# A hybrid S5 and RG-LRU layer on eight cores: the order of the lag products, the first S5 half step and the six GLU halves

### What does this kernel compute?

```python
h = rmsnorm(x, ln_g)
proj = h @ w_in
u_a, z_a, u_b, z_b, g_a, g_b = jnp.split(proj, cuts, axis=-1)
y_a, s5_new = s5_mixer(u_a, ...)              # complex diagonal scan, then C h + D u
y_a = jax.nn.gelu(y_a)
y_a = y_a * jax.nn.sigmoid(y_a @ w_glu + b_glu)   # the GLU
p_a = (y_a * jax.nn.silu(z_a)) @ w_pa
xc, conv_new = causal_conv(u_b, ...)
y_b, lru_new = rglru(xc, ...)                 # gates r, i, then a real diagonal scan
p_b = (y_b * jax.nn.silu(z_b)) @ w_pb
m = jax.nn.sigmoid(g_a) * p_a + jax.nn.sigmoid(g_b) * p_b
out = x + m @ w_out
```

### What was edited?

In `plan()` the first half step `z` (0, 0) moves ahead of `kv`, and in the front part the GLU halves move: half 0 of the first third goes from the fifth half step to the sixth, half 1 of the first third from the sixth half step to behind it, and half 0 of the second third from behind the sixth half step to the RG-LRU's first period, where VectorE does it after the cast of the second third. The thirds of `zb`, the stage `y` (1, 1) and the stores behind it are reordered around these. `ZCS` moves one `zc` third from the first period to the fourth.

```diff
-ZCS = (0, 2, 1, 1, 1, 2, 2, 2, 0)
-GLU_Z = {(0, 2): (0, 0), (1, 2): (1, 0)}
-GLU_REC = {2: (1, 1), 3: (0, 2), 4: (1, 2)}
+ZCS = (0, 1, 1, 1, 2, 2, 2, 2, 0)
+GLU_Z = {(1, 2): (0, 0)}
+GLU_REC = {1: (0, 1), 2: (1, 1), 3: (0, 2), 4: (1, 2)}
...
     yield "cc", 4, 0
+    yield "z", 0, 0
     yield "kv", 0, 0
-    yield "z", 0, 0
     yield "za", 2, 0
...
     yield "z", 1, 1
-    yield from zb_at("zb", 1, 4)
+    yield from zb_at("zb", 1, 3)
     yield "y", 0, 1
-    yield from zb_at("zb", 4, 5)
+    yield from zb_at("zb", 3, 4)
     yield "z", 0, 2
-    yield from zb_at("zb", 5, 8)
-    yield "glu", 0, 0
-    yield from zb_at("zb", 8, 9)
-    yield "z", 1, 2
+    yield from zb_at("zb", 4, 7)
     yield "y", 1, 1
     yield "shout", 0, 1
-    yield from zb_at("zb", 9, 12)
-    yield "glu", 1, 0
-    yield from zb_at("zb", 12, ZBS)
+    yield from zb_at("zb", 7, 9)
+    yield "z", 1, 2
+    yield from zb_at("zb", 9, 11)
+    yield "glu", 0, 0
+    yield from zb_at("zb", 11, ZBS)
     if who == "act":
-        yield "glu", 0, 1
+        yield "glu", 1, 0
         yield "ub", 0, 0
         yield "y", 0, 2
         yield "ub", 0, 1
     else:
         yield "ub", 0, 0
         yield "ub", 0, 1
-        yield "glu", 0, 1
+        yield "glu", 1, 0
         yield "y", 0, 2
...
-            elif stage == "glu" and (k, u) == (0, 1):
+            elif stage == "glu" and (k, u) == (1, 0):
                 glu(k, u)
...
                 tap(0, 0)
                 tap(0, 1)
-                if k in GLU_REC:
+                if k in GLU_REC and k > 1:
                     glu(*GLU_REC[k])
...
                 tap(1, 2)
                 cast(1)
+                if k == 1:
+                    glu(*GLU_REC[k])
                 tap(2, 0)
```

### What does the profiler show before the change?

How to read it: one execution, slowest core, us unless ns; L and a number is a source line. 1 busy time by engine, 2 the same in 40 slices (tenths; PEclk the granted TensorE clock), 3 DMA queues, 4 the chain that set the end, 5 groups by cost and what they waited for, 6 DMA issues and landing times.

```text
span 616.0 us, 10440 instructions; the slowest of 8 cores (611.4 to 616.0 us)
## 1 busy us (share of the span) xinstructions
PE 528.7 (86%) x3737; PEld 334.1 (54%) x3744; DVE 451.1 (73%) x589; ACT 321.7 (52%) x409; POOL 66.8 (11%) x116
## 2 busy tenths in 40 slices
PE   0268889898929889997999999599999999999994
PEld 0245578565516556554566656256666666655442
DVE  3587983999997668998999999857444444447775
ACT  3698480464305579996999999921111010123342
POOL 4501010020000001110111202101100310000000
PEclk9999995998967999997999999789999999999998
DMA  8977382067114043021131121105712771102884
GB/s 198 293 250 132 80 158 53 1 108 143 18 17 101 12 112 52 1 35 19 18 52 18 22 39 27 17 10 121 179 26 39 107 136 49 36 1 102 296 302 154
DMA packets 26467, 54.44 MB, mean 88 GB/s; under 512 B 3792, under 2 KB 11120, under 8 KB 26416
## 3 DMA queue, kind: packets, MB, share of 16 engines
q0 software_dynamic: 10048, 17.35, 18.7%
q1 hardware_dynamic: 15792, 35.86, 18.6%
q10 hardware_dynamic: 576, 0.56, 0.3%
HBM read 57.43 MB, written 13.14 MB: 115 GB/s over the span
## 4 chain that ended last, share of the span: by engine, by line
PE 54%; DVE 25%; issue 9%; ACT 6%; DMA 4%; SPq 1%; DVEq 0%; ACTq 0%
PE slot L622 21%; PE slot L768 10%; PE slot L758 9%; PE slot L749 5%; DVE R L1232 5%; DMA ybz_w<-x_all 4%; PE slot L656 4%; DVE R L1271 3%; DVE R L1263 2%; PE slot L674 2%; DVE R L1254 2%; DVE R L1188 1%; DVE R L1189 1%; PE slot L725 1%; DVE R L1171 1%
## 5 line engine op out<-in xcount | busy, mean ns | idle before, releaser
L622 PE MATMUL slot<-hT,ring 128*128 128x352 bf16 x1536 | 253.4, 323 | 19.9 <-ACT R L932 7.8
L622 PEld LDWEIGHTS slot<-hT,ring 128*128 128x128 bf16 x1536 | 152.7, 101 | 110.7 <-issue 25.9
L939 ACT ACTIVATE R<-slot 128x704 bf16<-128x704 f32 x24 | 18.2, 757 | 118.4 <-PE slot L622 112.8
L1232 DVE SCALAR_TENSOR_TENSOR R<-slot,fvec,R 128x704 f32<-128x704 f32 (+1 forms) x72 | 68.0, 951 | 13.1 <-ACT R L895 5.0
L758 PE MATMUL slot<-ybz_w,ring 128*128 128x352 bf16 x384 | 61.2, 312 | 0.0
L656 PE MATMUL slot<-hT,ring 128*128 128x356 bf16 (+2 forms) x384 | 60.6, 311 | 0.0
L768 PE MATMUL slot<-R 128*128 128x512 bf16 (+1 forms) x266 | 58.7, 379 | 0.3
L1333 POOL DMA_DIRECT2D ring<-w_in_h x40 | 21.4, 537 | 289.8 <-PE slot L622 162.7
L1291 DVE SCALAR_TENSOR_TENSOR R<-R,slot 128x352 f32<-128x352 bf16 x48 | 22.8, 516 | 40.4 <-PE slot L749 40.4
L656 PEld LDWEIGHTS slot<-hT,ring 128*128 128x128 bf16 x384 | 37.4, 98 | 20.0 <-issue 0.3
L758 PEld LDWEIGHTS slot<-ybz_w,ring 128*128 128x128 bf16 x384 | 37.5, 98 | 19.7
(11 more groups left out here) (181 smaller groups left out, 736.5 us busy)
## 6 DMA issues: line engine op xcount, KB each, us to landing
ring<-w_in_h POOLq DMA_DIRECT2D x40, 256.0 KB, 4.4
R<-x_all SPq DMA_DIRECT2D x17, 512.0 KB, 11.8
y_all<-R SPq DMA_DIRECT2D x9, 512.0 KB, 2.7
ybz_w<-x_all SPq DMA_DIRECT2D x8, 512.0 KB, 14.2
d_u<-R SPq DMA_DIRECT2D x3, 704.0 KB, 5.3
R<-d_u SPq DMA_DIRECT2D x24, 88.0 KB, 3.0
d_y<-R SPq DMA_DIRECT2D x3, 704.0 KB, 4.4
R<-d_y SPq DMA_DIRECT2D x24, 88.0 KB, 3.0
```

Source lines behind the costliest of these rows:

```text
L622: m = e.matmul(out[:, 512 * h:512 * h + HB], lhsT=w[:, kk, :], rhs=hT[:, kk, t0:t0 + HB], start=kk == 0, stop=kk == 7)
L1232: e.scalar_tensor_tensor(out=o, in0=tap_in(("ub", k, v), v, w), scalar=cw[w], in1=o, op0=ALU.mult, op1=ALU.add).then_inc(s_cv, 1)
```

### What were the times without the change?

| | before |
|---|---|
| median of 3 runs | 618.6 us (618.35 to 619.44) |
| the profiled execution: its time | 617.68 us |
| its span (slowest core, number 2) | 616.0 us |
| spans of the 8 cores | 611.4 to 616.0 us |
| TensorE, VectorE, ScalarE busy | 528.7, 451.1, 321.7 us |
| share of the chain that ended last | PE 54%, DVE 25%, issue 9%, ACT 6%, DMA 4% |
| one projection third (16 matmuls) in that chain | 2.39 us |

### What was predicted before the run?

The prediction took VectorE to set the order where the change acts, TensorE's projections filling in around it. Its terms, 2 - 10.4 + 10 + 1.5, gave about +3, taken as +1.6: 620.2 us, range 614.5 to 624.5.

### Faster or slower?

The edit cost 0.96% of the run time.

The kernel with the change took 624.82 us (median of 4 runs, 624.25 to 625.70) where the kernel before took 618.84 beside it: a ratio of 1.0096, with a 95% interval of 1.0080 to 1.0112. It is 6.0 us slower. The prediction had the direction, but said 620.2 us with an upper end of 624.5.

What follows compares the result with a forecast made beforehand.

Steps and rivals of the forecast that it cites:

- The second half step about 2 us later: S5 scan's second half step: TensorE's products for it stand behind the lag products and other work, so about +2 us.
- The front loses two waits, a pre-multiplication and two products: -10.4 us: Before the RG-LRU: VectorE loses waits of 3.71 and 3.30 us, a 1.62 us pre-multiplication, two 0.89 us products; -10.4 us.
- The first period: +10 us: RG-LRU's first period: TensorE's projection waits for the late GLU half's bank; taps start at 248 instead of 238, +10 us.
- The fourth period's extra third: +1.5 us, partly hidden: RG-LRU's fourth period: one projection third more, of 2.4 us, partly hidden, +1.5 us.
- the discount: End of the sum: about +3 taken as +1.6, since TensorE's first-period wait may be shorter than assumed.

### Why was the prediction right in direction and wrong in size?

The main cause of the loss is the GLU half that now sits in the RG-LRU's first period. On one chip the stretch from the RG-LRU's first taps to its first scan grew by 11.4 us (34.4 to 45.8, means of eight cores), more than the 10.3 us that the front won by giving the half away. With TensorE's projection third put ahead of the half in that period (and ScalarE's square root behind both), the stretch was 38.8 us, with the half's work still in it. On the chip of the repeat, with the lag products put back too, it was 39.2. So about 7 of the 11.4 us were the wait for a PSUM bank and TensorE's slow third behind it, and not the work.

The kernel took 6.0 us more where 1.6 was forecast. Step by step, from the first traces of the two kernels (the first pair) and from new traces of both on one other chip (the repeat):

- "The second half step about 2 us later" was right in kind and too small: 4.4 us in the first pair, 3.6 in the repeat. The prediction counted what stands in TensorE's queue ahead of that step, and saw that the lag products would have to wait for VectorE. It did not count their pace: they took 13.6 us instead of 11.8 (means of eight cores in the first pair), because all pairs now run 0.43 us apart where the first ones (ten on core 2) had run at 0.22. With the lag products alone put ahead again, VectorE reached the RG-LRU 4.1 us earlier, and the last scan was 4.4 us earlier: the whole of it lies on the path to the end. The 11 us that VectorE had seemed to win at the start came back as a wait of 12.63 us one half step later.
- "The front loses two waits, a pre-multiplication and two products: -10.4 us" held: 9.9 us in the first pair and 10.3 in the repeat, from the second half step's scan to the first taps. Had TensorE been the limit there, less would have shown.
- "The first period: +10 us" was right in its mechanism and too small: 11.4 us in both. The rule was read from the third period, which already had a GLU half with a late product and a projection third behind it: 9.6 us from the end of the half's first product to the last taps. Here that path took 8.5 us on core 2 (234.17 to 242.66, with a wait of 7.69 us) and 8.9 on the mean of the cores. What the prediction left out lies ahead of the half: 1.8 us of waits, most of them on the four cores where a convolution third took over 3 us instead of 2.37 and the taps behind it waited 2.6 to 2.9 us.
- "The fourth period's extra third: +1.5 us, partly hidden" came to 2.0 us in both pairs, of the 2.39 us that a third takes.
- The step that failed most plainly is the last: from a sum of about +3 the prediction went to +1.6, since TensorE's wait in the first period might be shorter than assumed. The path from product to taps was shorter, but by 0.6 to 0.7 us, and the period as a whole cost 1.4 us more than the sum held for it. A sum from rows was cut by a guess with no row behind it. With the terms as measured in the repeat, 3.6 - 10.3 + 11.4 + 2.0 = 6.7 us (the third period gave 0.3 back), and the time rose by 5.9. The lag products (1.6 us too few), the first period (1.4 too few), the fourth (0.5) and the discount (1.5) make up the difference together.

How much the two costs were worth is shown by taking both away: with the lag products ahead again and the projection third ahead of the half in the first period, the kernel took 615.76 us where the change took 624.12 and the kernel before 618.21 on the same chip. So what is left, the GLU halves half a step later, is worth 2.4 us, although the front alone gains more than 10: the half's work has to be done in the first period after all (4.8 us there, of which 1.9 are the longer wait for a convolution third ahead of the half, and 1.2 more in the second), and the projection third has moved to the fourth (2.0).

TensorE's slow pace is seen in three places of the change: a projection third of 2.55 us took 4.35 after 6.92 us of idling, the lag products came every 0.43 us from the start after 2.91 us of idling, and the convolution third early in the first period took 3.38 us instead of 2.37 after waits of 1.73 and 1.16. The two paces are about a factor of two apart, as the clock's two levels (1.2 and 2.4 GHz) are; the mean granted clock in the core's stretch from 203 to 250 us of the change was 0.85 (0.57 in 203.9 to 211.9), and 1.00 in the answering stretch of the kernel before. The last of these rows is the kernel before in its lag products:

```profile
211.00:245.00 34.00, 29.52 (x264) 19.19 (x262) 24.44 (x28) 29.65 (x37) 2.23 (x4) 1.00 0.33 68
```

```profile
203.00:250.00 47.00, 35.14 (x287) 22.01 (x285) 28.66 (x33) 31.76 (x38) 1.58 (x3) 0.85 0.22 45
203.90:211.90 8.00, 6.84 (x85) 4.82 (x83) 5.92 (x8) 4.79 (x6) 0.00 (x0) 0.57 0.20 80
```

```profile
92.08:101.57 9.49, 9.49 (x47) 9.43 (x46) 0.00 (x0) 0.00 (x0) 0.00 (x0) 0.50 0.42 96
```

(Stretches of core 2, in the kernel before, in the change twice, and in the kernel before: from and to, length, busy time and instructions of PE, PEld, DVE, ACT and POOL, then granted clock, DMA share and GB/s.) The Trainium skill, page "TensorE: Matmul & The Clock Gate", Part 1, says that the array's clock drops to half when TensorE has been idle and rises again under work; the projection third behind the wait of 6.92 us agrees, with a granted clock of 0.57 in it (234.3 to 238.6 us) and 1.00 behind it. The lag products of the kernel before do not: the clock there fell after ten pairs that TensorE had run without a gap (1.57 us of idling ahead of them, a granted clock of 1.00 in 89.86 to 92.08 us), and stayed at 0.50 for the 9.49 us of the others, again without a gap. So idling alone does not account for the slow lag products, and what let the first ten pairs run fast before, and none now, stays open.

### What carries over to other kernels?

Where results of several stages rotate through the same few banks, a stage whose reader comes late in its own queue blocks whatever is produced two places behind it; put producers whose results are read at once ahead of it, and look up in the reader's order when the bank comes free. A wait that a reorder removes from one engine comes back one step later if the other engine's queue still holds the same work ahead of the next step, so count that queue through to the second consumer. And a term read from rows is not to be cut because the total looks large.

### What did the runs show that was not expected?

The same kernel took 618.2 to 618.8 us on two chips and 623.0 on another, a difference nearly as large as the effect studied; ratios of kernels timed on different chips (0.9992 and 1.0096) overstated what one edit was worth (6.4 us by those ratios, 4.5 us against the other edit's kernel on one chip). The record shows where the difference sat: on the slower chip the first four cores of the kernel before had a median span of 620.0 us at a granted clock of 0.948, the other four 614.2 at 0.957, and on the chip of the repeat both halves had 614 (runs under 630 us). On those other four cores the change with the lag products put back took 616.3 us, with the projection third ahead of the half 616.1, and with both 611.4; the change itself took 620.8 on the same four cores of the repeat's chip. Read so, each edit is worth 4.5 to 4.7 us and both together 9.4.

And part of a loss went back at the end: 6.4 us at the fourth scan was 4.8 at the RG-LRU's last scan in the repeat, where the last stretch took 14.4 us in the kernel before and 12.8 in the change (last two scans, means of eight cores). On core 2 VectorE waited 5.11 us there in the kernel before and 3.43 in the change, behind three projection thirds that TensorE formed in 9.00 us at a granted clock of 0.81 and in 7.32 us at 1.00. In the change's first trace six cores took 12.8 us for the same stretch and two 15.7, so it varies from core to core.
